# Gamma and beta of the layer norms moved from the token-major pass on DVE to the transposed copies on ACT and DVE, with the token-major copy made by POOL

## The edit

`normalise(t)` now makes only `(r - mean) * rstd`, in place in `r`, one pass over 1024 columns for the first token tile and two over 512 for the second. `turn_x` turns `r`. ACT applies gamma and beta while it makes xhi from PSUM (two activations of 256 columns per bank, with scale and bias per partition), and DVE makes an f32 copy `xT` with gamma and beta and subtracts xhi from that (`make_xT`). POOL makes the token-major `xtok = r * g_bc + b_bc`, two passes of 1024 columns for each token tile; at the very last norm it makes only the first tile, and DVE makes the second, in two halves. Left out below: the two new semaphores, and calls of `split_x(..., l, i)` and `turn_x(..., r)` that are alike.

```diff
...
                         chunk(c, tiles(ple_gate_w[l], 4 * kk, 4, cg * W, W), (4, W))
                         c += 1
 
-            sp.wait_ge(xtok_made, 16 * DEPTH - 2)
+            sp.wait_ge(xtok_made, 8 * DEPTH - 1)
             sp.dma_start(out[0, 0:P, :], xtok[:, 0, :]).then_inc(out_done, 16)
             for h in range(2):
-                sp.wait_ge(xtok_made, 16 * DEPTH - 1 + h)
+                sp.wait_ge(last_made, h + 1)
                 sp.dma_start(out[0, P:T, W * h:W * h + W], xtok[:, 1, W * h:W * h + W]).then_inc(out_done, 16)
             sp.wait_ge(out_done, 48)
 
...
                                        p[l, 0].rearrange("(t p) d -> p t d", p=P)).then_inc(p_in, 16)
                         pool.dma_start(S[:, 4, :], ple_gate_b[l:l + 1, :].to_broadcast([P, D])).then_inc(pb_in, 16)
 
+
+                    pool.wait_ge(gb_in, 32 * (nn + 1))
+                    for t in range(TT if nn < 4 * DEPTH - 1 else 1):
+                        pool.wait_ge(xhat_made, 3 * nn + 2 * t + 1)
+                        link(nc.gpsimd.tensor_tensor(xtok[:, t, :], r[:, t, :], g_bc[:, :], ALU.mult))
+                        ins = nc.gpsimd.tensor_tensor(xtok[:, t, :], xtok[:, t, :], b_bc[:, :], ALU.add)
+                        ins.then_inc(xtok_made, 1)
                     if nn < 4 * DEPTH - 1:
-                        pool.wait_ge(xtok_made, 4 * (nn + 1))
+                        pool.wait_ge(xtok_made, 2 * (nn + 1))
                         if i == 0:
                             pool.wait_ge(sc_made, l + 1)
                         load_gb((nn + 1) // 4, (nn + 1) % 4)
...
                         hi(c + 3 * u + 2, 2 * j)
                 made[0] += FFN_CHUNKS - 3
 
-            def split_x(n):
+            def split_x(n, l=None, i=None):
 
 
                 for b in range(4):
                     act.wait_ge(xhat_T, 4 * n + b + 1)
-                    half_x = ps[:, 2 + b, :].rearrange("p (k t) -> p k t", k=2)
-                    nc.scalar.copy(xhi[:, 2 * b:2 * b + 2, PAD:PAD + T], half_x).then_inc(xhi_made, 1)
+                    if l is None:
+                        ins = nc.scalar.copy(xhi[:, 2 * b:2 * b + 2, PAD:PAD + T],
+                                             ps[:, 2 + b, :].rearrange("p (k t) -> p k t", k=2))
+                    else:
+                        for k in (2 * b, 2 * b + 1):
+                            g = PC_G + 8 * i + k
+                            ins = nc.scalar.activation(xhi[:, k, PAD:PAD + T],
+                                                       ps[:, 2 + b, 256 * (k % 2):256 * (k % 2) + 256], ACT.Identity,
+                                                       scale=pc[:, l, g:g + 1], bias=pc[:, l, g + 32:g + 33])
+                    ins.then_inc(xhi_made, 1)
 
             def evac(l, dst, func, col, bank, signal, tiles=KW):
 
...
                 his(base + AT_IN + 3)
                 if l == 0:
                     act.wait_ge(pc_made, DEPTH)
-                split_x(4 * l + 1)
+                split_x(4 * l + 1, l, 0)
                 if l == 0:
 
                     act.wait_ge(lam_abs, 1)
...
                         lo(c + 3 * u + 2, 2 * j)
                 made[0] += FFN_CHUNKS - 3
 
-            def make_low(n, whole=False):
+            def make_xT(n, l=None, i=None):
+
+
+                def low(b):
+                    nc.vector.tensor_tensor(xlo[:, 2 * b:2 * b + 2, PAD:PAD + T], xT[:, 2 * b:2 * b + 2, :],
+                                            xhi[:, 2 * b:2 * b + 2, PAD:PAD + T].bitcast(F32),
+                                            ALU.subtract).then_inc(xlo_made, 1)
 
                 for b in range(4):
                     dve.wait_ge(xhi_made, 4 * n + b + 1)
-                    nc.vector.tensor_tensor(xlo[:, 2 * b:2 * b + 2, PAD:PAD + T],
-                                            ps[:, 2 + b, :].rearrange("p (k t) -> p k t", k=2),
-                                            xhi[:, 2 * b:2 * b + 2, PAD:PAD + T].bitcast(F32),
-                                            ALU.subtract).then_inc(xlo_made, 1)
-                if whole:
-                    for b in range(4):
-                        nc.vector.tensor_copy(wide[:, W * b:W * b + W], ps[:, 2 + b, :]).then_inc(xT_made, 1)
+                    if l is None:
+                        ins = nc.vector.tensor_copy(wide[:, W * b:W * b + W], ps[:, 2 + b, :])
+                    else:
+                        for k in (2 * b, 2 * b + 1):
+                            g = PC_G + 8 * i + k
+                            ins = nc.vector.tensor_scalar(xT[:, k, :], ps[:, 2 + b, 256 * (k % 2):256 * (k % 2) + 256],
+                                                          pc[:, l, g:g + 1], pc[:, l, g + 32:g + 33], ALU.mult, ALU.add)
+                    ins.then_inc(xT_made, 1)
+                    dve.wait_ge(xT_made, 4 * n + b + 1)
+                    low(b)
 
             def half_of(a, t, c):
                 return a[:, t, W * c:W * c + W]
...
                 if nn == 0:
                     dve.wait_ge(x_in, 32)
                 else:
-                    dve.wait_ge(xtok_made, 4 * nn)
+                    dve.wait_ge(xtok_made, 2 * nn)
 
                 def normalise(t):
 
-                    dve.wait_ge(gb_in, 32 * (nn + 1))
-                    dve.wait_ge(var_made, 2 * nn + t + 1)
-                    for c in range(2):
-                        ins = nc.vector.scalar_tensor_tensor(half_of(r, t, c), half_of(r, t, c), mv[:, t, 0:1],
-                                                             g_bc[:, W * c:W * c + W], ALU.subtract, ALU.mult)
-                        link(ins)
                     dve.wait_ge(rstd_made, 2 * nn + t + 1)
-                    for c in range(2):
-                        nc.vector.scalar_tensor_tensor(half_of(xtok, t, c), half_of(r, t, c), rstd[:, t:t + 1],
-                                                       b_bc[:, W * c:W * c + W], ALU.mult,
-                                                       ALU.add).then_inc(xtok_made, 1)
+                    for c in range(1 + t):
+                        part = r[:, t, :] if t == 0 else half_of(r, t, c)
+                        nc.vector.tensor_scalar(part, part, mv[:, t, 0:1], rstd[:, t:t + 1],
+                                                ALU.subtract, ALU.mult).then_inc(xhat_made, 1)
 
                 for a, (t, c, make) in enumerate(quarters):
                     make()
...
                 normalise(1)
                 los(upto)
                 if nn < 4 * DEPTH - 1:
-                    make_low(nn + 1, whole=i == 0)
+                    make_xT(nn + 1, l, i)
 
             def residual(t, c, acc):
 
...
                                         ALU.mult).then_inc(lam_made, 1)
 
             los(1)
-            make_low(0)
+            make_xT(0)
             for l in range(DEPTH):
                 base = l * CHUNKS
                 kv = (base + AT_STEP - 2, base + AT_STEP - 1)
...
                 dve.wait_ge(if_done, l + 1)
                 nc.vector.tensor_copy(ifc[:, :], ps[:, 6, 0:16]).then_inc(ifc_made, 1)
 
-                dve.wait_ge(xtok_made, 4 * (4 * l + 1))
+                dve.wait_ge(xtok_made, 2 * (4 * l + 1))
                 nc.vector.memset(gl[:, :, 0:TAPS - 1], 0.0)
                 nc.vector.memset(axp[:, :, 0:LTAPS - 1], 0.0)
                 nc.vector.memset(vext[:, :, :, P:P + 1], 1.0).then_inc(pads_made, 1)
...
                 norm(l, 3, [(t, c, lambda a=a, t=t, c=c: embedded(a, t, c)) for a, (t, c) in enumerate(BY_COLUMNS)],
                      base + CHUNKS + 2)
 
+            dve.wait_ge(gb_in, 32 * 4 * DEPTH)
+            for c in range(2):
+                dve.wait_ge(xhat_made, 12 * DEPTH - 1 + c)
+                link(nc.vector.tensor_tensor(half_of(xtok, 1, c), half_of(r, 1, c), g_bc[:, W * c:W * c + W], ALU.mult))
+                nc.vector.tensor_tensor(half_of(xtok, 1, c), half_of(xtok, 1, c), b_bc[:, W * c:W * c + W],
+                                        ALU.add).then_inc(last_made, 1)
+
 
         @block.tensor
         def _(pe):
...
 
                 for t in range(TT):
                     for k in range(KD):
-                        if n > 0 and k % 4 == 0:
-                            pe.wait_ge(xtok_made, 4 * (n - 1) + 2 * t + 1 + k // 4)
+                        if n > 0 and (k == 0 or t == 1 and k == 4):
+                            pe.wait_ge(xhat_made, 3 * (n - 1) + 1 + t + (k > 0))
                         if n > 0 and n % 4 == 0 and t == 0 and k == 4:
                             pe.wait_ge(z_made, n)
                         ins = nc.tensor.transpose(ps[:, 2 + k // 2, 256 * (k % 2) + P * t:256 * (k % 2) + P * t + P],
...
                 ffn(base + AT_FFN1, 2 * l * NFF, nn, late=parameters if l == 0 else None)
                 if l == 0:
                     pe.wait_ge(pc_made, DEPTH)
-                turn_x(nn + 1, xtok)
+                turn_x(nn + 1, r)
 
 
```

(15 more changed lines are left out.)

## What the kernel has to compute

```python
DEPTH, SEQ, D_MODEL = 2, 256, 1024
def _layernorm(x, g, b):
    mu = jnp.mean(xf, axis=-1, keepdims=True)
    var = jnp.mean(jnp.square(xf - mu), axis=-1, keepdims=True)
    return ((xf - mu) * lax.rsqrt(var + LN_EPS) * g + b)
...
for i in range(DEPTH):
    x = _layernorm(ALPHA * x + 0.5 * _swiglu(x, ffn_w_in[i, 0], ffn_w_out[i, 0]), ln_g[i, 0], ln_b[i, 0])
    mix = _token_mix(x, w_in[i], ...)          # four gated mixers
    x = _layernorm(ALPHA * x + mix, ln_g[i, 1], ln_b[i, 1])
    x = _layernorm(ALPHA * x + 0.5 * _swiglu(x, ffn_w_in[i, 1], ffn_w_out[i, 1]), ln_g[i, 2], ln_b[i, 2])
    e = sigmoid(x @ ple_gate_w[i] + ple_gate_b[i]) * (p[i] @ ple_w[i])
    x = _layernorm(ALPHA * x + e, ln_g[i, 3], ln_b[i, 3])
```

## Where the time went without the edit

| | us |
|---|---|
| median of 3 runs | 1568.52 |
| lowest, highest | 1565.24, 1569.11 |
| the profiled execution, its time | 1565.24 |
| its span in the profile | 1563.4 |
| PE busy in matmuls | 1474.4 (94%) |
| DVE busy | 999.2 (64%) |
| ACT busy | 671.8 (43%) |
| POOL busy | 56.2 (4%) |
| chain that ended last: PE, DVE, ACT | 87%, 10%, 2% |

### Profiler output for the unedited kernel

How to read it: one execution, slowest core, us unless ns; L and a number is a source line. 1 busy time by engine, 2 the same in 40 slices (tenths; PEclk the granted TensorE clock), 3 DMA queues, 4 the chain that set the end, 5 groups by cost and what they waited for, 6 DMA issues and landing times.

```text
span 1563.4 us, 25156 instructions
## 1 busy us (share of the span) xinstructions
PE 1474.4 (94%) x10518; PEld 1389.0 (89%) x10518; DVE 999.2 (64%) x1109; ACT 671.8 (43%) x665; POOL 56.2 (4%) x108
## 2 busy tenths in 40 slices
PE   7999989999998899999789999899999988999996
PEld 7999979999898799999589999899998987999974
DVE  3544477988975664455764445679889657554466
ACT  4444434634535444444333444347444444443441
POOL 6000000000000010000000000000000001000000
PEclk9999989999999999999989999899999999999998
DMA  9655524545544575555545555344544445655542
GB/s 305 199 187 188 185 85 162 176 134 176 163 137 134 161 227 187 188 174 175 161 162 191 185 188 188 108 135 149 176 162 162 135 139 173 199 184 189 187 142 73
DMA packets 168221, 263.10 MB, mean 168 GB/s; under 512 B 9118, under 2 KB 101616, under 8 KB 168144
## 3 DMA queue, kind: packets, MB, share of 16 engines
q1 hardware_dynamic: 163616, 249.66, 48.9%
q0 software_dynamic: 4528, 12.32, 2.6%
HBM read 260.89 MB, written 1.05 MB: 168 GB/s over the span
## 4 chain that ended last, share of the span: by engine, by line
PE 87%; DVE 10%; ACT 2%; issue 1%; DMA 0%; SPq 0%; DVEq 0%; ACTq 0%
PE ps L1179 26%; PE ps L1181 26%; PE ps L1180 26%; PE ps L1400 3%; PE ps L1207 2%; PE ps L1209 2%; DVE wlo L713 2%; DVE big L776 2%; PE ps L1214 1%; DVE xtok L781 1%; DVE big L800 1%; DVE stats L787 1%; DVE big L840 1%; ACT whi L503 1%; PE ps L1331 1%
## 5 line engine op out<-in xcount | busy, mean ns | idle before, releaser
L713 DVE TENSOR_TENSOR wlo<-raw,whi 128x2048 fp32r<-128x2048 f32 x234 | 534.6, 2289 | 361.1 <-ACT whi L503 360.5
L503 ACT CAST whi<-raw 128x2048 fp32r<-128x2048 f32 x234 | 446.4, 1908 | 574.7 <-PE ps L1181 518.6
L1179 PE MATMUL ps<-xhi,whi 128*128 128x256 f32 x2272 | 645.5, 284 | 4.6 <-DVE wlo L713 4.3
L1181 PE MATMUL ps<-xhi,wlo 128*128 128x256 f32 x2272 | 643.4, 283 | 0.0
L1180 PE MATMUL ps<-xlo,whi 128*128 128x256 f32 x2272 | 642.5, 283 | 0.0
L1179 PEld LDWEIGHTS ps<-xhi,whi 128*128 128x128 f32 x2272 | 431.2, 190 | 7.3 <-DVE wlo L713 4.7
L1180 PEld LDWEIGHTS ps<-xlo,whi 128*128 128x128 f32 x2272 | 431.3, 190 | 1.6
L1181 PEld LDWEIGHTS ps<-xhi,wlo 128*128 128x128 f32 x2272 | 430.7, 190 | 0.0
L1181 PE MATMUL ps<-whi,hid 128*128 128x512 f32 x352 | 138.9, 395 | 0.0
L1179 PE MATMUL ps<-whi,hid 128*128 128x512 f32 x352 | 138.8, 394 | 0.0
L1180 PE MATMUL ps<-wlo,hid 128*128 128x512 f32 x352 | 138.8, 394 | 0.0
(11 more groups left out here) (233 smaller groups left out, 1368.4 us busy)
## 6 DMA issues: line engine op xcount, KB each, us to landing
raw<-in_ffn_w_in SPq DMA_DIRECT2D x176, 512.0 KB, 4.7
raw<-in_w_in SPq DMA_DIRECT2D x136, 512.0 KB, 4.5
raw<-in_ffn_w_out SPq DMA_DIRECT2D x88, 512.0 KB, 4.2
raw<-in_w_br SPq DMA_DIRECT2D x32, 512.0 KB, 4.7
raw<-in_w_out SPq DMA_DIRECT2D x16, 512.0 KB, 4.7
raw<-in_ple_gate_w SPq DMA_DIRECT2D x16, 512.0 KB, 4.8
g_bc<-in_ln_g POOLq DMA_DIRECT2D x8, 512.0 KB, 4.0
b_bc<-in_ln_b POOLq DMA_DIRECT2D x8, 512.0 KB, 5.7
```

Of the source, the lines that this page charges most:

```text
L503: nc.scalar.copy(whi[:, slot, :], raw[:, slot, :]).then_inc(whi_made, 1)
L713: nc.vector.tensor_tensor(wlo[:, slot, :], raw[:, slot, :], whi[:, slot, :].bitcast(F32), ALU.subtract).then_inc(wlo_made, 1)
L1179: nc.tensor.matmul(dst, a_hi, b_hi, start=start, stop=False, skip_group_check=True)
L1181: return nc.tensor.matmul(dst, a_lo, b_hi, start=False, stop=stop, skip_group_check=True)
```

## Timing with the edit

The kernel now needs 1.6% more time.

| | before | changed |
|---|---|---|
| median, us | 1567.78 (4 runs) | 1593.76 (4 runs) |
| lowest, highest, us | 1565.24, 1569.11 | 1588.93, 1596.06 |
| time of the profiled execution, us | 1565.24 | 1596.43 |
| its span, us | 1563.4 | 1594.3 |

The changed kernel is slower: ratio 1.0164, 95% interval 1.0137 to 1.0191, or 26 us.

A forecast was written before the change was run, and what follows sets the result against it. The prediction took PE to bound the kernel, idle at the norms while DVE normalises. Its terms, 11 + 2 - 2 - 3 = 8 us off 1568.5, gave 1560 us, range 1551 to 1569.

The forecast's parts named there:

- PE is idle at the norms while DVE normalises: At the eight layer norms PE only transposes tokens after the last matmul and otherwise stands idle while DVE normalises.
- One pass for the first token tile, put at 1.2 us: Tokens 0 to 127: four DVE passes (1.52 + 1.41 us) become one of 1.2 us, saving about 1.7 us where rstd is early.
- The wait for rstd: First token tile: where DVE must now wait for POOL's rstd, the single pass saves only 0.8 us.
- The second tile's transposes 0.7 us sooner: Tokens 128 to 255: DVE waits for POOL's rstd, its 0.89 us shrinks a little, transposes start some 0.7 us sooner.
- At the third norm PE has other products to do, so 1.3 us there: Saving of 1.3 us at each of five norms feeding a next stage; at a layer's third, PE has other products meanwhile.
- xlo takes 1.6 us a bank and is mostly covered: Two scalar passes and a subtraction per bank, about 1.6 us, mostly covered by PE's high products; 2 us lost.
- A shorter wait lets PE keep more of its clock: Second transposes take 1.97 us against 1.23 because PE leaves the wait slow; a shorter wait gains 2 us.
- Three microseconds lost at the end: At the end DVE adds gamma and beta in four more passes and POOL makes the first output tile late: 3 us lost.
- The way to slower that was named: POOL's new and DVE's wlo and xT passes stretch each other; late xlo at seven norms costs 14 us; slower 0.12.

## Looking back

### Why the prediction was wrong: POOL's passes shut DVE out while they ran

The forecast was 1560 us, 8 us faster; the changed kernel took 1593.8, 26 us slower.

**The main cause.** POOL's new passes over 1024 columns (2.34 to 2.41 us each when they run alone) and three kinds of DVE pass that work from SBUF to SBUF, the second tile's scalar passes and the subtractions that make xlo and wlo, exclude each other for the length of an instruction. With POOL's passes cut to one column, and every wait and all work of the other engines kept, the kernel took 1551.2 us: the passes' presence costs 41 to 43 us, and everything else that the change does is worth about 15 us, where the forecast's sum was 8. DVE's scalar passes of the second token tile sum to 43.1 us in the changed kernel and 8.0 with the narrow POOL passes, its xlo subtractions to 38.2 and 22.1, and PE's waits for both to 59.1 and 25.1 us. The Trainium skill ("SBUF — State Buffer", section "Who interferes with whom") says that DVE and GpSimd share a pair of ports under an exclusive lock, taken by whichever starts first, that `tensor_scalar` can enter a form that uses it and that `tensor_tensor` with both inputs in SBUF meets GpSimd's reads. The trace agrees: a scalar pass that started 0.06 us after a POOL pass took 2.55 us instead of 0.54. At the second norm of each layer the order of the records does not fit that rule (last section).

**PE is idle at the norms while DVE normalises.** Right: 38.1 us of waits for the normalised tokens before, 48.4 in the changed kernel, and 21.1 in both kernels in which the second tile's scalar passes took 0.54 us each (POOL's passes narrow, or begun only after both tiles were normalised).

**One pass for the first token tile, put at 1.2 us.** Right in kind, and too dear: it takes 0.80 us. The wait for rstd was foreseen rightly: POOL's operation shrank from 0.89 to 0.57 us, and DVE waits 1.0 us for it.

**The second tile's transposes 0.7 us sooner.** This is the step that failed. From the start of the second `bn_aggr` to the first transpose of the second tile it took 2.7 us at the first norm before, and 3.8 in the changed kernel (206.80 to 210.62), with the other half of them another 2.5 us later. With POOL's passes narrow it is 1.8 us (206.46 to 208.26), 0.9 sooner. The forecast's sum put POOL's copy at nothing at the seven norms that feed a stage: it looked at whether POOL's rstd comes in time, and not at what POOL does next: its pass over the first tile has nothing left to wait for when rstd is done, and so starts 0.06 us before the very DVE pass that rstd releases.

**At the third norm PE has other products to do, so 1.3 us there.** This failed with it: the third norms became the dearest. From the first `bn_aggr` of that norm to the next DVE pass that waits for PE's products it took 28.2 and 26.9 us before (first and second layer), 34.7 and 33.2 in the changed kernel, and 25.7 in both layers with the narrow passes. So 12.9 of the 30.9 us by which the two profiled spans differ lie there. In the first layer PE waits 2.4 and 1.8 us for the second tile and 2.75 us for xlo; the granted clock, 1.00 just before that last wait, is then 0.50 (1.2 GHz) from 760 to 764 us, and matmuls of 512 columns take 0.63 us where they take 0.39 in the same stage with the narrow passes:

```profile
760.03 0.80 PE L1206 MATMUL ps<-whi,xhi 128*128 128x512 f32 x1 [2.75 <-DVE xlo L768]
760.62 0.63 PE L1207 MATMUL ps<-wlo,xhi 128*128 128x512 f32 x1
```

**xlo takes 1.6 us a bank and is mostly covered.** Right where it runs alone: two scalar passes of 0.98 together and a subtraction of 0.69; PE then waits 4.0 us for it in all, at the third norms, where 2 were counted. Held by POOL, the first two banks take 2.8 us each, and PE, which never waited for xlo before, waits 10.7 us.

**A shorter wait lets PE keep more of its clock.** In part. With the narrow passes the second eight transposes of the first norm take 1.66 us, of the second norm 1.11, where they took 1.97 before. In the changed kernel the wait is longer, and four of them alone take 1.11. The granted clock in the 7 us from the end of the first norm's transposes was 0.80 before, 0.83 in the changed kernel and 0.85 with the narrow passes. What the longer waits of the third norm cost in clock is larger, and the forecast had no term for it.

**Three microseconds lost at the end.** 4.5 were lost, 0.4 with the narrow POOL passes (1540.6 - 1532.98 = 7.6 us from the last `bn_aggr`, where the kernel before takes 7.3). The four passes that DVE adds there cost little; what costs is the hold of the two scalar passes, 5.03 us where they take 1.00 with the narrow passes.

**The way to slower that was named.** Its mechanism, POOL and DVE stretching each other, was the right one, with a chance of 0.12 to be slower at all and a price of 14 us for late xlo. The price failed: it went by POOL's rstd operation, 0.89 us beside DVE and 0.57 alone, and counted only late xlo. That operation lost 0.32 us to DVE; a POOL pass of 2.34 us took 2.0 us from a DVE pass of 0.54, and the pass it met first was the one on PE's path. Of the two kinds of DVE pass that were named, the wlo subtractions were held where POOL's copy was moved onto them; the passes that make the transposed copy `xT` from PSUM were not held (last section).

Moving POOL's passes is no cure by itself. Started after both tiles were normalised they left the kernel at 1577.2 us, and after xlo at 1567.1, level with the kernel before: there they held the wlo passes (three in 11.1 us instead of 6.9), and DVE waited 4.8 us for the copy before the last norm of each layer. Whether a copy made by another engine would keep the 15 us was not tried.

### What to carry to other kernels

Work moved to POOL was not free here, because DVE had SBUF-to-SBUF work on the path at the same time. Before such a move, look in the trace for what DVE does in the microseconds in which POOL would run, and count up to a whole POOL instruction as lost for a DVE pass that meets it. A short POOL operation that is longer beside DVE (0.89 us for 0.57) was the sign of it in the profile before; it did not say how long DVE would be held by a longer one. When one engine waits longer, look also at its clock behind the wait. A cheap test is to narrow the suspect's passes to one column with every wait kept.

### What the runs showed of the hardware

The hold works both ways, and lasts to the end of the other engine's instruction. In the kernel with one-column POOL passes, at the third norm (timeline of DVE, then of POOL):

```profile
736.57 2.28 DVE L730 TENSOR_TENSOR wlo<-raw,whi 128x2048 fp32r<-128x2048 f32 x1
```

```profile
735.58 0.20 POOL L472 TENSOR_TENSOR xtok<-big,g_bc 128x1 f32<-128x1 f32 x1
735.85 0.39 POOL L473 TENSOR_TENSOR xtok<-xtok,b_bc 128x1 f32<-128x1 f32 x1
736.73 2.17 POOL L472 TENSOR_TENSOR xtok<-big,g_bc 128x1 f32<-128x1 f32 x1 [0.49 <-DVE big L802]
```

One column takes POOL 0.20 us, or 2.17 when a wlo pass of DVE began 0.16 us earlier: it ends just after that pass does. DVE's scalar passes that read PSUM were not held: two of 256 columns take 0.98 us beside a POOL pass (at 217.96 us of the changed kernel) and 0.99 with the narrow passes.

At the second norm of each layer the pair of DVE's scalar passes over the second tile took 6.43 us, not 5.04 as at the first, though POOL's record of its pass begins 1.3 us after DVE's. Two DMA issues of POOL stand there, but with POOL's passes held until after both tiles, the same DVE passes take 1.00 us beside the same issues. What held them in those 1.3 us stays open; POOL's spans in the records are rough.
